# Feed-forward inputs by seven products over halves, with the weight sums on GpSimd

**Trace summary.** The page is one execution under the profiler, slowest core; times in us unless marked ns, Lnnn a source line. Parts: engine busy times, 40 slices in busy tenths (PEclk is TensorE's granted clock), DMA queues, the critical chain, the costliest instruction groups (busy, mean ns, idle before and its releaser), DMA issues.

```text
span 1584.0 us, 19586 instructions
## 1 busy us (share of the span) xinstructions
PE 1549.6 (98%) x7529; PEld 1294.3 (82%) x7529; DVE 805.2 (51%) x911; ACT 607.6 (38%) x848; POOL 198.4 (13%) x220
## 2 busy tenths in 40 slices
PE   7999999999999999999999998899999999999998
PEld 6888888888888889888888887688888878788877
DVE  4434335235866646533434324678888865432243
ACT  5212212226566226221222223466666633222134
POOL 4555555301200002000000001100000000000001
PEclk9999999999999999999999999999999999999999
DMA  5544444331231322223233232122122232323321
GB/s 176 159 146 133 154 150 133 119 101 59 84 107 53 107 82 79 89 97 106 85 101 106 81 105 80 53 54 79 53 79 71 62 106 80 107 89 97 106 79 54
DMA packets 135595, 152.96 MB, mean 97 GB/s; under 512 B 3281, under 2 KB 123213, under 8 KB 135549
## 3 DMA queue, kind: packets, MB, share of 16 engines
q1 hardware_dynamic: 131100, 137.40, 27.4%
q0 software_dynamic: 4304, 14.88, 3.2%
q10 hardware_dynamic: 144, 0.04, 0.0%
HBM read 150.08 MB, written 2.23 MB: 96 GB/s over the span
## 4 chain that ended last, share of the span: by engine, by line
PE 91%; DVE 4%; ACT 2%; issue 1%; POOL 1%; DMA 0%; DVEq 0%; POOLq 0%; ACTq 0%
PE ps L1816 28%; PE ps L1818 28%; PE ps L1817 28%; PE ps L2203 1%; PE ps L2103 1%; DVE al L1230 1%; PE ps L2213 1%; PE ps L2186 1%; PE ps L2212 1%; PE ps L2185 1%; POOL acc L562 0%; DVE tt L1218 0%; PE ps L1900 0%; ACT wh L650 0%; DVE wl L1147 0%
## 5 line engine op out<-in xcount | busy, mean ns | idle before, releaser
L1816 PE MATMUL ps<-ah,wh 128*128 128x512 f32 (+1 forms) x1584 | 613.0, 387 | 12.5 <-DVE al L1230 5.8
L1818 PE MATMUL ps<-ah,wl 128*128 128x512 f32 (+1 forms) x1584 | 601.2, 380 | 0.0
L1817 PE MATMUL ps<-al,wh 128*128 128x512 f32 (+1 forms) x1584 | 600.5, 379 | 0.0
L1147 DVE TENSOR_TENSOR wl<-raw,wh 128x2048 fp32r<-128x2048 f32 x94 | 215.2, 2289 | 376.1 <-ACT wh L650 375.8
L650 ACT ACTIVATE wh<-raw 128x2048 fp32r<-128x2048 f32 x94 | 179.9, 1914 | 478.3 <-PE ps L1818 478.3
L1816 PEld LDWEIGHTS ps<-ah,wh 128*128 128x128 f32 x1584 | 299.1, 189 | 69.6 <-DVE al L1230 7.4
L1818 PEld LDWEIGHTS ps<-ah,wl 128*128 128x128 f32 x1584 | 298.3, 188 | 56.7
L1817 PEld LDWEIGHTS ps<-al,wh 128*128 128x128 f32 x1584 | 298.7, 189 | 51.7
L1816 PE MATMUL ps<-rh,wh 128*128 128x512 f32 (+1 forms) x368 | 139.9, 380 | 0.0
L1817 PE MATMUL ps<-rl,wh 128*128 128x512 f32 (+1 forms) x368 | 139.8, 380 | 0.0
L1818 PE MATMUL ps<-rh,wl 128*128 128x512 f32 (+1 forms) x368 | 139.7, 380 | 0.0
(11 more groups left out here) (344 smaller groups left out, 1728.2 us busy)
## 6 DMA issues: line engine op xcount, KB each, us to landing
raw<-in_w_ffn_in SPq DMA_DIRECT2D x43, 1024.0 KB, 5.1
raw<-in_w_ffn_out SPq DMA_DIRECT2D x22, 1024.0 KB, 4.9
raw<-in_w_in SPq DMA_DIRECT2D x36, 512.0 KB, 4.9
raw<-in_w_in SPq DMA_DIRECT2D x14, 1024.0 KB, 5.7
ada_raw<-in_w_ada POOLq DMA_DIRECT2D x24, 512.0 KB, 4.5
raw<-in_w_mix_in SPq DMA_DIRECT2D x10, 1024.0 KB, 5.2
raw<-in_w_mix_out SPq DMA_DIRECT2D x4, 1024.0 KB, 5.0
raw<-in_w_branch_a SPq DMA_DIRECT2D x4, 1024.0 KB, 5.1
```

The source lines that it names most:

```text
L1147: nc.vector.tensor_tensor(wl[n % 2][:], raw[n % 2][:], wh[n % 2][:].bitcast(fp32), ALU.subtract).then_inc(lo_done, 1)
L1816: nc.tensor.matmul(bank, w[0], m[0], start=start, stop=False, skip_group_check=shared)
L1817: nc.tensor.matmul(bank, w[0], m[1], start=False, stop=False, skip_group_check=shared)
L1818: return nc.tensor.matmul(bank, w[1], m[0], start=False, stop=stop, skip_group_check=shared)
```

**Old kernel.**

| | before |
|---|---|
| time, median of 3 | 1586.16 us |
| span of the profiled execution (its own time) | 1584.0 us |
| TensorE matmul busy | 1549.6 us (98%) |
| VectorE busy | 805.2 us (51%) |
| ScalarE busy | 607.6 us (38%) |
| GpSimd busy | 198.4 us (13%), nearly all of it before 300 us |
| mean granted TensorE clock | 0.996 of 2.4 GHz |
| chain that ended last | PE 91%, DVE 4%, ACT 2% |
| split of a slot's weights, VectorE (128x2048, L1147) | 2289 ns each |
| GpSimd add, 128x512 / 128x256 / 128x128 | 1325 / 773 / 463 ns each |
| VectorE 128x512 with two operands in SBUF | 0.68 us |

**Task.**

```python
def swiglu(x, w_in, w_out):
    gate, up = jnp.split(x @ w_in, 2, axis=-1)
    return (jax.nn.silu(gate) * up) @ w_out
...
    for l in range(DEPTH):
        h = swiglu(rmsnorm(x, norm_ffn1_pre[l]), w_ffn1_in[l], w_ffn1_out[l])
        x = x + FFN_RESIDUAL_SCALE * rmsnorm(h, norm_ffn1_post[l])
        h = mixer(rmsnorm(x, norm_mix_pre[l]), w_mix_in[l], ...
        x = x + rmsnorm(h, norm_mix_post[l])
        h = swiglu(rmsnorm(x, norm_ffn2_pre[l]), w_ffn2_in[l], w_ffn2_out[l])
        x = x + FFN_RESIDUAL_SCALE * rmsnorm(h, norm_ffn2_post[l])
```

**Modification.** Of the eleven pairs of a feed-forward input, the first stays. For each of the other ten, gate and up columns make one product of halves: rows of the weight split in two (B1x, B2x), its two sets of columns (up is Bx1, gate is Bx2), and tokens split in two. Seven products over 4 blocks of rows and 256 tokens replace eight (the Winograd form of Strassen's scheme). GpSimd forms four sums of weights per pair (T1, T2, T3 of 128x1024, T4 as two of 128x512). VectorE forms the sums of activations once per feed-forward part. The split into high and low parts now goes in 14 pieces of 128x512 per pair, in a ring of seven. The products are joined by ScalarE copies out of PSUM and VectorE additions, tokens in halves. The rounds over `w_ada` are put between the weight sums, one per pair, ten in all; the other fourteen come after the last weight sum. Tiles `sg`, `gt`, `rh`, `rl` now lie in `hid`, `ah` and `al`.

```diff
+PRODUCTS = ("B11", "T1", "T2", "B22", "T3", "B21", "T4")
+T_SUMS = {"T1": 1, "T2": 2, "T3": 3, "T4": 4}
+S_READY = {"T1": 1, "T2": 2, "B22": 3, "T3": 4}
+OPENS = ("B11", "T1", "B21")
+BANK1, BANK2, BANK5 = (0, 1), 4, 5
...
+            t4 = sb("t4", [P, 2, 2, SLOT], where=inner)
...
+        def weight_of(f, name, nb):
+            if name == "T4":
+                return t4_of(f, nb)
+            tile = {"T1": t1, "T2": t2}[name] if name in ("T1", "T2") else raw_of(f, "B12" if name == "T3" else name)
+            return tile[:, :, nb * P:(nb + 1) * P]
+        def moving_of(name):
+            low, high = slice(0, KD // 2), slice(KD // 2, KD)
+            if name in ("B11", "T2"):
+                return ah[:, low, COLS[name == "T2"]], al[:, low, COLS[name == "T2"]]
+            if name in ("B21", "T4"):
+                return ah[:, high, COLS[name == "T4"]], al[:, high, COLS[name == "T4"]]
+            n = {"T1": 0, "T3": 1, "B22": 2}[name]
+            return sh[:, n, :, :], sl[:, n, :, :]
...
@@ SyncE: loads of one pair
+                def pair_blocks(i, par):
+                    before = f * NSP + par - 1
+                    up, gate = sp.snap(i * 2 * CB + ((par + 1) * CB + FF)), sp.snap(i * 2 * CB + (par + 1) * CB)
+                    sp.wait_ge(sub_lo, i * 2 * SUBS + (SUBS * before + 4))
+                    block("B11", bass.ds(up, CB))
+                    sp.wait_ge(sub_lo, i * 2 * SUBS + (SUBS * before + 10))
+                    block("B12", bass.ds(gate, CB))
+                    block("B22", bass.ds(gate, CB))
+                    sp.wait_ge(sub_lo, i * 2 * SUBS + (SUBS * before + 14))
+                    block("B21", bass.ds(up, CB))
...
@@ GpSimd
-            pool.wait_ge(sc_done, 1)
-            with pool.Fori(0, 3 * KD) as j:
-                chain.enter(j, 3)
+            def weight_sums(f, i, par, first=False):
+                n = f * NSP + par
+                for name in ("B11", "B12"):
+                    pool.wait_ge(raw_block[name], i * 32 + 16 * (n + 1))
+                if first and f:
+                    pool.wait_ge(x_ready, XB[2] + 2)
+                    pool.wait_ge(x_odd, XO[2] + 6)
+                nc.gpsimd.tensor_tensor(t1, raw_of(f, "B12"), raw_of(f, "B11"), ALU.subtract).then_inc(t_sum, 1)
+                pool.wait_ge(raw_block["B22"], i * 32 + 16 * (n + 1))
+                pool.wait_ge(t_sum, i * 10 + (5 * n + 1))
+                if first and not f:
+                    pool.wait_ge(sum_done, NORM[0] + 1)
+                nc.gpsimd.tensor_tensor(t2, raw_of(f, "B22"), t1, ALU.subtract).then_inc(t_sum, 1)
+                nc.gpsimd.tensor_tensor(raw_of(f, "B12"), raw_of(f, "B22"), raw_of(f, "B12"), ALU.subtract).then_inc(t_sum, 1)
+                pool.wait_ge(raw_block["B21"], i * 32 + 16 * (n + 1))
+                pool.wait_ge(t_sum, i * 10 + (5 * n + 2))
+                if first:
+                    pool.wait_ge(slot_used, BASE_IN[f] + 2)
+                else:
+                    pool.wait_ge(sub_lo, i * 2 * SUBS + SUBS * n)
+                for nb in range(2):
+                    cols = slice(nb * P, (nb + 1) * P)
+                    nc.gpsimd.tensor_tensor(t4_of(f, nb), raw_of(f, "B21")[:, :, cols], t2[:, :, cols], ALU.subtract).then_inc(t_sum, 1)
+            def ada_load(j):
                 pool.dma_start(ada_raw[:, :, :], WAD[:, :, bass.ds(j * P, P)]).then_inc(ada_in, 16)
+            def ada_sums(j):
                 pool.wait_ge(ada_in, j * 16 + 16)
                 chain.link(nc.gpsimd.tensor_tensor(ada_raw[:, :, :], ada_raw[:, :, :],
                                                    sc[:, :].unsqueeze(2).to_broadcast([P, KD, P]), ALU.mult))
@@ -583,9 +710,27 @@
                 chain.link(nc.gpsimd.tensor_tensor(ada_raw[:, 0:2, :], ada_raw[:, 0:2, :], ada_raw[:, 2:4, :], ALU.add))
                 nc.gpsimd.tensor_tensor(ada[:, bass.ds(j * P, P)], ada_raw[:, 0, :], ada_raw[:, 1, :],
                                         ALU.add).then_inc(ada_step, 1)
-
                 pool.wait_ge(ada_step, j + 1)
-            chain.leave(3 * KD)
+            ada_load(0)
+            pool.wait_ge(sc_done, 1)
+            for par in range(2):
+                weight_sums(0, 0, par, first=par == 0)
+                ada_sums(par)
+                ada_load(par + 1)
+            with pool.Fori(1, NSP // 2) as i:
+                chain.enter(i, 6, 1)
+                for par in range(2):
+                    weight_sums(0, i, par)
+                    ada_sums(pool.snap(i * 2 + par))
+                    ada_load(pool.snap(i * 2 + (par + 1)))
+            chain.leave(NSP // 2)
+            with pool.Fori(0, 3 * KD - 1 - NSP) as j:
+                chain.enter(j, 3)
+                ada_sums(pool.snap(j + NSP))
+                ada_load(pool.snap(j + (NSP + 1)))
+            chain.leave(3 * KD - 1 - NSP)
+            ada_sums(3 * KD - 1)
...
+            for par in range(2):
+                weight_sums(1, 0, par, first=par == 0)
+            with pool.Fori(1, NSP // 2) as i:
+                for par in range(2):
+                    weight_sums(1, i, par)
...
@@ ScalarE, ffn
+                def sub(s, i, n):
+                    n, q = n + (s - 1) // SUBS, (s - 1) % SUBS
+                    name, nb = PRODUCTS[q // 2], q % 2
+                    if name in T_SUMS:
+                        act.wait_ge(t_sum, i * 10 + (5 * n + T_SUMS[name] + (nb if name == "T4" else 0)))
+                    else:
+                        act.wait_ge(raw_block[name], i * 32 + 16 * (n + 1))
+                    nc.scalar.activation(block_of(wh, f, s), weight_of(f, name, nb), ACT.Copy).then_inc(sub_hi, 1)
...
+                def moving_sum(target, source):
+                    act.wait_ge(s_sum, 4 * f + {"S1": 1, "S3": 2, "S2": 3, "S4": 4}[source])
+                    at = {"S1": xg_quarter(1, 1), "S3": xg_quarter(1, 0), "S2": xg_quarter(0, 0), "S4": xg_quarter(0, 1)}[source]
+                    nc.scalar.activation(target, at, ACT.Copy).then_inc(s_hi, 1)
+                def gate(h, i, n, par):
+                    act.wait_ge(gate_ready, i * 4 + (2 * n + h + 1))
+                    nc.scalar.activation(hid[:, bass.ds(i * 4 + (2 * par + 2), 2), COLS[h]], (gate1, gate2)[h][:], ACT.Silu).then_inc(gate_silu, 1)
+                def pair(i, par, during, final=False):
+                    n = f * NSP + par
+                    if final:
+                        i, par, n = 0, NSP - 1, (f + 1) * NSP - 1
+                    def used(s):
+                        act.wait_ge(sub_used, i * 2 * SUBS + (SUBS * n + s))
+                    for k in range(7):
+                        if not final or 2 * k + 8 <= SUBS:
+                            used(2 * k + 1)
+                            sub(2 * k + 8, i, n)
+                        if k < 3:
+                            used(2 * k + 2)
+                            if k == 0:
+                                if n or not isinstance(i, int) or i:
+                                    act.wait_ge(half_done, i * 2 + n)
+                                source, target = ps[:, BANK1[par % 2], :], up1
+                            elif k == 1:
+                                source, target = ps[:, BANK5, :], gate2
+                            else:
+                                source, target = ps[:, BANK1[par % 2], :], gate1
+                            nc.scalar.activation(target[:], source.rearrange("p (c t) -> p c t", c=2), ACT.Copy).then_inc(copied, 1)
+                        if not final or 2 * k + 9 <= SUBS:
+                            used(2 * k + 2)
+                            sub(2 * k + 9, i, n)
+                        if k in (4, 5):
+                            gate(k - 4, i, n, par)
+                        if during:
+                            during(k)
...
@@ VectorE, ffn
-                def pair(i, units=()):
-
-                    initial = isinstance(i, int) and i == 0
-                    if initial and f:
-                        inverse(stage, 4)
-                    lo(base_in + 2, i)
-                    if initial:
-                        if f:
-                            dve.wait_ge(rb_done, NORM[stage] + 1)
-                        else:
-                            variance(stage, 4)
-                        chain.link(nc.vector.tensor_copy(rstd[:], ps[:, 4, :]))
-                    else:
-                        dve.wait_ge(hid_ready, i + f * NFO)
-                    dve.wait_ge(slot_used, i * 2 + (base_in + 1))
-                    gate = ps[:, 6:8, :] if isinstance(i, int) and i == 0 else ps[:, 0:2, :]
-                    nc.vector.tensor_tensor(gt[:], gate, r2, ALU.mult).then_inc(gt_done, 1)
-                    for j in units:
-                        unit(j)
-                    dve.wait_ge(silu_done, i + (f * NFO + 1))
-                    dve.wait_ge(slot_used, i * 2 + (base_in + 2))
-                    nc.vector.tensor_tensor(gt[:], sg[:], ps[:, 2:4, :], ALU.mult).then_inc(ut_done, 1)
```

(194 more changed lines are left out.)

119 lines of the change are left out of this document (93 added, 26 removed).

**Forecast.** TensorE bounds both inputs before; after, VectorE's and GpSimd's shared SBUF work comes level with it or above. First input +18, second -10, late rounds +16, starts and ends +4: +28 us, 1614 us; predicted 1612 us, range 1578 to 1640.

**After the run.** The edit cost 9.2% of the run time.

The changed kernel took 1732.58 us (median of 4 runs, 1732.32 to 1733.32), the one before 1586.09 us beside it: ratio 1.0922, 95% interval 1.0907 to 1.0938. It is 146 us slower. The profiled execution spans 1731.6 us.

The account below looks back on a forecast made before the run.

Parts of the forecast that it names:

- TensorE's cost of a pair: Feed-forward inputs: 168 matmuls of 256 tokens take 20.0 us per pair against 21.7; 34 us saved over 20 pairs if all keeps up.
- The exclusion: Second input: VectorE's and GpSimd's two-operand SBUF work adds to 20 us per pair; taken as 20.7 against 21.7, 10 us gained.
- The first input: One w_ada round per pair adds 3.9 us of shared work, so 24; taken as 23.5 us per pair against 21.7, 18 us lost.
- The late rounds: Fourteen w_ada rounds after the weight sums, 151 us, make GpSimd's residual sum, which the carry-over awaits, about 16 us late.
- Start and end of the products: Starting and ending the products in the feed-forward inputs costs 1 to 2 us each time, 4 us in all.
- The way to the other side: Engines interleave, TensorE paces both inputs, only late rounds cost: -34 + 16 + 4, 1572 us; faster by over 0.2%: chance 0.2.

**Why the prediction was wrong, and where it was right.**

**The main cause.** VectorE's splits read two operands from SBUF, GpSimd's sums do too, and they get their operands by turns, one instruction of VectorE between two of GpSimd. GpSimd makes three sums of 2.4 to 2.8 us in a row as soon as their weights land; in those 8 us VectorE gets through only three instructions that need 0.68 us each, and TensorE waits for the join behind them. With the splits reading one operand from PSUM (stale values, so the kernel serves for its time alone), and nothing else changed in loads, sums or order, it took 1632.0 us for 1732.6: 100.6 of the 146.5 us lost. The second cause, the `w_ada` rounds left for after the weight sums, is worth 23.4 us (1709.2 us without thirteen of them). With both edits it took 1598.8 us.

**TensorE's cost of a pair: right.** The 21.7 us of 96 matmuls of 512 tokens were put against 20.0 us for 168 matmuls of 256. With the weight sums cut to 8 columns and thirteen late rounds left out, pairs took 20.2 us.

**The exclusion: right in kind, wrong in what was made of it.** It was read from a GpSimd sum that ended 1.76 us after a split's end, and the shared work was added up: 10.8 us of VectorE and 9.2 us of GpSimd per pair, "level with TensorE", so 20.7 us per pair in the second input and a gain of 10 us there. This is the step that failed. An inner pair took 27.2 us, and nine pairs of the second input lost 44 us. The sum of two engines' work says how long a shared resource is in use over a pair, and it supposes that either can work while the other rests. Here GpSimd idled 14.5 us of each pair, since the load of its operands waits for VectorE's tenth split, and then wanted 8 us at once. VectorE could not use the idle time: its ring of seven pieces was full, and the next piece came only as TensorE went on (ScalarE, which makes the high parts ahead of VectorE, stood idle for 65.0 us before the pieces from loaded weights until TensorE had used a block). That turns matter, not totals, is shown by the sums cut into pieces of 256 elements: more work for GpSimd, and 1671.7 us, 60.9 us less. Pairs then took 21.6 us in the second input and 24.6 us in the first, where 20.7 and 23.5 us had been foretold: adding up the work came near only where the turns were short, and partly by luck, since the pieces make more work than was added up (16 pieces of 0.74 us and 19 of VectorE's instructions at 0.60 us are 23.2 us, an estimate).

**The first input: the same step.** There 24 us of shared work with a `w_ada` round gave 23.5 us per pair; it took 27.0 us, and nine pairs lost 47 us. It is only 0.4 us per pair slower than the second input (26.6 us), where there are no rounds and 2.8 us less was foretold, which shows again that the total did not set the pace: the rounds fall after the sums, and GpSimd still idled 7 to 9 us before each pair.

**TensorE's clock: left out of the sum.** TensorE waited 4.5 us in each inner pair. In the pair shown by the trace the granted clock fell to 0.50 within that wait and stood there for some 6.8 us, 5.1 of them after the matmuls had begun again. With TensorE kept busy in that wait by 20 small matmuls the clock stayed at 0.99 and the kernel took 1716.1 us, so it is worth 16.5 us of the 146.5. These don't come on top of the 100.6 us: with the splits reading one operand from PSUM the waits went and the clock read 1.00 without any filling.

**The late rounds: near in size, wrong in the path.** 16 us was foretold, from fourteen rounds of 10.8 us against 120 us of output slots, with GpSimd's residual sum as what comes late. The way from the last pair of the first input to the mixer's first slot got 21.6 us longer, and leaving thirteen rounds out gave 23.4 us. But the residual sum still had 13.7 us of idle time ahead of it. What came late was a memset of GpSimd behind the last round: ScalarE waited 27.4 us for it before it emptied PSUM, and TensorE 18.9 us for ScalarE.

**Start and end of the products: mis-sized.** 4 us in all was assumed without a row. The first product pair of each input came 18.3 and 17.0 us late. Even with the later sums cut to 8 columns it stays 12 and 9 us late. In the kernel with both edits it is 15.5 and 12.6 us late, and there lie the 12.7 us by which that kernel is still slower than the one before. At the first start two splits took VectorE 4.55 us and then 4.08 us, and one activation sum 3.43 us, while GpSimd made the first weight sums. How the loss is shared between the exclusion, the extra activation sums and ScalarE's extra copies was not tried.

**The way to the other side** was that the two engines interleave well and only the late rounds cost, 1572 us. The nearest run to it, with the later sums cut to 8 columns and thirteen late rounds left out, took 1581.5 us, 4.5 us under the kernel before: with starts as they are, even the best case of this scheme has little to give here.

The Trainium skill, page "SBUF — State Buffer", section "SBUF: two separate sides", calls the shared port pair "an **exclusive lock**, not a bandwidth split", held for the whole instruction, and counts a VectorE instruction with two SBUF inputs among those that take it against a GpSimd instruction that reads SBUF. The trace agrees in the main: splits of 2.90 us at most with two SBUF operands, 0.69 us with one. The hold is a little shorter than the instruction as the profile shows it: a sum that takes 2.41 us undisturbed and a split, of which VectorE starts one each 0.60 us when undisturbed, took turns every 2.70 us and not every 3.0.

**What to carry to other kernels.**

Where VectorE and GpSimd share a path by turns, don't add up their work; find when GpSimd's instructions come in a row, and count how many VectorE instructions must pass between them before TensorE's next wait. Work moved to an idle engine wants one SBUF operand on VectorE's side (the other in PSUM) or short pieces on GpSimd's: here 100.6 and 60.9 us. Only the second is a kernel that can be used as it is; what it costs to have the right values in PSUM was not tried. And work that is pushed out of a loop behind it needs a place to end before somebody waits: thirteen rounds after the loop cost 23 us, though their engine was idle 87% of the time before.

**What the runs showed of the hardware that was not expected.**

Between two GpSimd instructions in a row VectorE got just one instruction in that reads two SBUF operands, with long sums and with short ones: a 0.68 us split took up to 2.90 us beside sums of 128x1024, and 1.22 us beside sums of 128x256.

The exclusion left some 0.2 to 0.3 us of each turn overlapped. Undisturbed, a sum of 128x256 takes 0.74 us and VectorE's splits start 0.60 us apart, 1.34 us together; in turns they took 1.17 us (four sums in 4.68 us). With sums of 128x1024 it was 2.70 us for 3.0.

A wait of 4.5 us in TensorE's stream brought 6.8 us at the lower of its two clock levels, 1.7 us in the wait and 5.1 us behind it, and over 180 us of such pairs the clock read 0.88, a quarter of the time at the lower level. With 20 small matmuls in each wait it read 0.99.
